# A hybrid decoder layer on eight cores: residual row blocks requested at group 30 of a mixed slot instead of its beginning

### What is the reference?

```python
h = rmsnorm(x, g_mix)
q, k, v, u, qm = split(h @ w_in)                    # 1024 -> 2048 columns
y_attn = dilated windows (128,1), (512,4), (2048,16) with ALiBi, 8 heads of 64,
         merged by their softmax denominators
y_pool = (trailing means over 2/4/8/16 positions - u) @ w_pool * pool_scale
y_mem  = softmax(qm @ km.T / 8) @ vm                # 256 memory tokens, 4 heads
x = x + concat(y_attn, y_pool, y_mem) @ w_out       # residual: reads x again
h2 = rmsnorm(x, g_ffn)
x = x + relu(h2 @ w_ff1)**2 @ w_ff2                 # 1024 -> 4096 -> 1024
return rmsnorm(x, g_final)
```

### What was edited?

The loads of residual row blocks 0 to 2 of block j, for j of 5 and more, are written in the program after the feed-forward matmuls of group 30 of the slot, and no longer ahead of group 0. Block 3 is still requested in the final norm of block j-1, and block 4 is as it was.

```diff
@@ -895,9 +895,6 @@
         def slot_mix(j):
             nxt = j + 1 if j + 1 < NT else None
             first = (j == NHALO)
-            if not first:
-                for tc in range(3):
-                    load_x1(j, tc)
             lag = 3 if first else 2
             at = attn_items(j, lag, 5 if first else 3)
             pool_ops = stage_pool(j)
@@ -909,6 +906,9 @@
             for g in range(n_ff):
                 if ff:
                     ff[g]()
+                if not first and g == 30:
+                    for tc in range(3):
+                        load_x1(j, tc)
                 if first and g == 34:
                     for tc in range(4):
                         load_x1(j, tc)
```

### What did one profiled run look like?

One profiled execution on the slowest core, in us unless ns is written; L12 is line 12 of the kernel. 1 busy time (PEld: TensorE's weight loads), 2 busy tenths in 40 slices (PEclk: granted clock), 3 DMA queues, 4 the chain that ended last, 5 costly groups with the idle time before them and its releaser, 6 DMA issues.

```text
span 1756.1 us, 30507 instructions; the slowest of 8 cores (1715.7 to 1756.1 us)
## 1 busy us (share of the span) xinstructions
PE 1619.6 (92%) x10320; PEld 859.1 (49%) x10320; DVE 995.3 (57%) x1613; ACT 754.8 (43%) x1481; POOL 59.4 (3%) x103
## 2 busy tenths in 40 slices
PE   4896786799999999999999989999899999999897
PEld 2455443454445544554455535554455545554443
DVE  4657454444656556755566555655566565655434
ACT  3427613345235552556245542555145633445112
POOL 2000000000000000000000000000000000000000
PEclk9999898888899999999999999999999999999899
DMA  9999999943553366333734464324633263235243
GB/s 219 240 181 187 165 205 187 178 126 109 180 186 109 121 211 195 141 133 123 230 123 156 145 207 148 144 109 142 248 113 149 100 240 138 97 121 203 108 156 120
DMA packets 67927, 280.68 MB, mean 160 GB/s; under 512 B 6080, under 2 KB 25792, under 8 KB 45120
## 3 DMA queue, kind: packets, MB, share of 16 engines
q1 hardware_dynamic: 37008, 215.19, 36.0%
q0 software_dynamic: 30768, 63.54, 18.5%
HBM read 278.09 MB, written 39.85 MB: 181 GB/s over the span
## 4 chain that ended last, share of the span: by engine, by line
PE 78%; DMA 10%; DVE 5%; issue 3%; ACT 3%; DVEq 0%; SPq 0%; ACTq 0%; POOL 0%; POOLq 0%
PE mm L447 31%; PE mm L869 22%; DMA ring<-wscratch 8%; PE sc L447 7%; PE ob L703 6%; PE sc L675 6%; PE sc L810 3%; PE tp L424 2%; DMA x<-xh 2%; PE mm L810 1%; ACT tmp L400 1%; DVE x L875 1%; DVE hb L414 1%; ACT P L677 1%; DVE x L836 1%
## 5 line engine op out<-in xcount | busy, mean ns | idle before, releaser
L447 PE MATMUL mm<-h2T,ring 128*128 128x512 bf16 x2080 | 498.9, 386 | 23.6 <-DVE qmB L584 11.9
L869 PE MATMUL mm<-ring,aT 128*128 128x512 bf16 x2048 | 487.8, 385 | 26.6 <-DMA ring<-wscratch 17.1
L677 ACT ACTIVATE P<-sc 128x512 bf16<-128x512 f32 x487 | 283.2, 595 | 257.7 <-PE sc L675 242.8
L857 DVE TENSOR_TENSOR aT<-tmp 128x512 bf16<-128x512 f32 x256 | 176.9, 691 | 268.6 <-ACT tmp L856 267.7
L869 PEld LDWEIGHTS mm<-ring,aT 128*128 128x128 bf16 x2048 | 194.4, 99 | 245.8 <-issue 69.7
L447 PEld LDWEIGHTS mm<-h2T,ring 128*128 128x128 bf16 x2080 | 198.0, 99 | 237.2 <-issue 52.1
L856 ACT ACTIVATE tmp<-mm 128x512 f32<-128x512 f32 x256 | 152.8, 597 | 347.1 <-PE mm L447 325.2
L875 DVE TENSOR_TENSOR x<-x,mm 128x512 f32<-128x512 f32 x256 | 174.9, 686 | 163.2 <-PE mm L869 159.0
L686 DVE TENSOR_TENSOR P<-P,E 128x512 bf16<-128x512 bf16 x448 | 185.9, 421 | 65.4 <-ACT P L677 63.8
L703 PE MATMUL ob<-P,Vd 128*128 128x128 bf16 x1792 | 178.0, 223 | 13.0 <-DVE P L686 12.9
L400 ACT ACTIVATE tmp<-x 128x1024 bf16<-128x1024 f32 x80 | 84.5, 1056 | 164.1 <-DVE x L815 77.2
(11 more groups left out here) (99 smaller groups left out, 1213.4 us busy)
## 6 DMA issues: line engine op xcount, KB each, us to landing
ring<-wscratch SPq DMA_DIRECT2D x173, 1024.0 KB, 6.5
wscratch<-w_ff POOLq DMA_DIRECT2D x16, 1024.0 KB, 142.1
out<-x POOLq DMA_DIRECT2D x32, 512.0 KB, 4.5
x<-xh SPq DMA_DIRECT2D x28, 512.0 KB, 20.2
xa<-xh POOLq DMA_DIRECT2D x20, 512.0 KB, 5.3
x<-xh POOLq DMA_DIRECT2D x20, 512.0 KB, 8.6
Vd<-Vd SPq DMA_DIRECT2D x33, 192.0 KB, 5.8
xa<-xh SPq DMA_DIRECT2D x12, 512.0 KB, 14.8
```

Of the source, the lines that this page charges most:

```text
L447: T.op("pe", lambda: nc.tensor.matmul(out_ap, lhsT=l, rhs=r, start=(i == 0), stop=(i == n - 1)), reads=reads, writes=[b_out], mark=(i == n ...
L677: T.op("act", lambda: nc.scalar.activation(out=P_[:], in_=s_, func=AF.Exp, bias=bt.get("bias", 0.0)), reads=[bs_], writes=[bP_])
L857: T.op("dve", lambda: nc.vector.tensor_tensor(out=aT[:, fl, :], in0=rt[:], in1=rt[:], op=ALU.mult), reads=[brt], writes=[b_aT[fl]])
L869: T.op("pe", lambda: nc.tensor.matmul(m_[:], lhsT=aT[:, fl, tc * 128:(tc + 1) * 128], rhs=pf[:, fl % 4, ch * 512:(ch + 1) * 512], start=(f ...
```

### How fast was the old version?

| | |
|---|---|
| time, median of 3 runs (lowest to highest) | 1740.71 us (1736.01 to 1760.82) |
| profiled execution, its own time | 1757.16 us |
| its span, slowest core (core 4) | 1756.1 us |
| spans of cores 0 to 7 | 1718.1, 1729.8, 1727.1, 1715.7, 1756.1, 1744.7, 1734.2, 1721.2 us |
| granted TensorE clock, cores 0 to 7 | 0.979, 0.979, 0.979, 0.982, 0.962, 0.964, 0.976, 0.981 |
| TensorE matmul busy | 1619.6 us (92%) |
| VectorE, ScalarE busy | 995.3 us (57%), 754.8 us (43%) |
| DMA | 280.68 MB; hardware queue 36.0%, software queue 18.5% of 16 engines |

### Did it help?

The edit saved 0.69% of the run time.

The change made the kernel a little faster. Over 15 runs of each, the median is 1729.83 us (before: 1740.18 us); the ratio to the kernel before is 0.9931, with a 95% interval of 0.9908 to 0.9954. The forecast was 1730 us.

A forecast was written before the change was run, and what follows sets the result against it. TensorE, 92% busy, was taken to set the time, so only its waits could be won back: 8 + 3 = 11 us off 1740.7, about 1730 us, 8 in 10 between 1714 and 1745.

The forecast's parts named there:

- TensorE sets the time, and only its waits can be won back: Whole kernel: TensorE is 92% busy, so a gain can come only from its waits.
- Eight microseconds off the waits in the first overlapped slot: Slot at 250 to 350 us: moving the three residual blocks takes 8 us off TensorE's waits of 13.8 and 6.7 us.
- the two reasons given: First overlapped slot: 1.57 MB leaves a stretch with full DMA engines; the awaited ring piece follows the blocks on their queue.
- Eight groups of slack for the piece requested after group 23: At group 30 the moved blocks follow the ring piece of group 23, which has eight groups of slack.
- Three microseconds from four output projections: GpSimd's first block load leaves four of five later output projections, shortening the second w_out wait by 0.75 us each, 3 us.
- The sum: Whole kernel: 8 us from the first overlapped slot plus 3 us from output projections, 11 us off 1740.7.
- The other side: Four slots: blocks leave GpSimd before group 19's ring piece; each 5 us late, no first-slot gain: 1761 us; slower over 2%: 0.03.

### Why was the prediction right, and which part of its sum was not?

**The outcome and its cause.** The kernel went from 1740.18 to 1729.83 us mainly because three 512 KB residual loads of one single block, block 5, no longer stand on SyncE's queue ahead of a 1 MB weight piece that TensorE needs four groups after it is requested. With only block 5's loads moved the kernel took 1731.66 us (0.9965 of the kernel before, 0.9949 to 0.9981), with all others moved and block 5's left it took 1739.67 us (1.0025, 1.0004 to 1.0047). TensorE's wait for that piece, which it needs in group 8 of the slot, fell from 14.1 to 4.6 us (mean of 8 cores). With block 5's loads back ahead of the slot and all others moved it was 16.1 us.

**TensorE sets the time, and only its waits can be won back: right.** Outside of waits for transfers the slots take the same time before and after: from the end of one output projection to the start of the next, 174.9 to 175.0 us for block 6 on all eight cores in the profile after, and on six before (180 us on the two whose clock was lower).

**Eight microseconds off the waits in the first overlapped slot: right in size.** The slot is that of block 5, the first with a feed-forward beside it. The 8 us were picked between two costs of 1.57 MB, 5.4 us at the speed of all engines and 13 us at that of the queue, and meant for two waits, of 13.8 and 6.7 us. Measured: 9.5 us off the first, the wait in group 8, nothing off the second (8.0 us before, 8.1 us after, mean of 8 cores), and 29.5 - 21.9 = 7.6 us off all waits for weight pieces from block 4's output projection to block 5's. With both kernels run on one chip the mean of the eight cores' spans fell from 1725.8 to 1718.8 us, by 7.0 us.

**Its mechanism: one of the two reasons given is the main one, and the size came from the other.** The prediction gave two reasons side by side: a stretch with full DMA engines is relieved of 1.57 MB, and the awaited piece follows the blocks on the same queue. The second is the main one. With block 5's loads at group 4, inside the full stretch but behind the piece, the wait was 4.5 us and the ratio 0.9963 (0.9946 to 0.998), as with only block 5's loads at group 30 (4.4 us, 0.9965). The bytes are then still in the stretch and cost next to nothing in total, so that their cost came out near the gain is in part luck. With them issued early again, but by ScalarE on a queue of its own, the wait was 7.5 us, where it is 14.1 us in one queue and 5.4 us with the loads out of the way; but all waits for weight pieces in that stretch summed to 26.1 us, against 29.5 and 22.0 us, since other pieces came later. How much is the order in the queue and how much the sharing of full engines is therefore not settled. The full engines seem to be the condition that makes the place matter: in the next slot, block 6's loads stood at the same place of the same queue before the change (weight pieces took 6.8 us to land there, the median of one core, and 20.4 us in block 5's), and TensorE waited for no weight piece in the whole slot.

The Trainium skill (DMA: Bandwidth & Descriptors, section on queues, rings and completion order) says that each DMA engine consumes the descriptors of one ring in order, and takes turns, packet by packet, between the queues that have work for it. The measured waits agree with it: 14.1 us with one queue, 7.5 us with two, and not all the way down to 5.4 us. No view here shows the order of the packets.

**Eight groups of slack for the piece requested after group 23, behind which the loads now go out: right, but the wrong piece to look at.** That piece stands ahead of the blocks. The one behind them is requested after group 31 and needed in group 36; on five of eight cores TensorE waited 1.1 to 6.2 us for it, 2.3 us over the eight. With block 5's loads at group 40 this wait was gone on every core, and the mean of the cores' spans was 1715.7 us (1718.8 us with group 30, on another chip; the ratios, 0.9954 and 0.9946, do not tell the two apart).

**Three microseconds from four output projections: wrong.** The step was that a residual load which GpSimd sends during the output projection lengthens TensorE's wait for the second w_out piece, by 0.75 us in each of four; no row gave that size. The load did leave (after the change the blocks of one slot go out at 709.15 us, and nothing follows the store of 811.58 us), and the wait did not: summed over the output projections it was 14.3 us on the slowest core before and 15.6 us after, 10.2 and 9.6 us as the mean of 8 cores. An output projection that waits for nothing takes 14.0 us; what seven of them took above that was 15.2 us before and 13.5 us after (mean of 8 cores), but 15.6 us when the kernel after was run again, and 16.6 us with all loads but block 5's moved. By the mean of the cores' spans the kernel with every load moved was 0.5 us faster than the one with block 5's alone.

**The sum came out at 11 us, and 10.4 us were measured,** though one of its two terms is zero: that it came this close is luck. The slowest core gained more than the mean: on one chip its span fell from 1737.6 to 1728.3 us, by 9.3 us, the mean of the cores by 7.0 us. Each long wait also costs something behind it, which was in no term: the eight matmuls after a wait of 7.64 us took 3.57 us where eight others take 1.89 us, as at the lower of TensorE's two clocks (1.2 and not 2.4 GHz). In the 20 us that held the long wait on core 0 before the change (280 to 300 us) the granted clock was 0.66. Whether that, or the chance of which core meets which wait, makes up the difference was not separated.

**The other side.** The feared case, ring pieces of group 19 coming late in the four slots in which GpSimd now sends three blocks just before them, did not occur: between 670 and 1600 us the only waits of TensorE for weight pieces are those of the output projection. A cost of up to 0.5% for the later blocks' move (ratio 1.0025, 1.0004 to 1.0047, with block 5's left in place) is not confirmed by the kernel with all moved, and stays open. In that run's profile block 5's own slot, with its loads where they were before, was also 2.8 us longer (213.6 against 210.8 us), so the later blocks need not be the cause.

### What carries over to other kernels?

Ask of a prefetch not only whether it is early enough, but which urgent transfer is requested behind it on the same queue, and with how much slack; here 1.57 MB in front of a piece with four groups of slack, on full engines, was 9.5 us of wait on the engine that sets the time. Loads that nothing needs for a long time belong behind the urgent ones. Another queue is the second choice: it took 6.6 of 8.7 us off that wait here, but only 3.4 of 7.5 us off all waits of the stretch. A load without a wait of its own starts as soon as the instruction before it on its queue has been issued, not at the group in which it is written (the three loads written at group 30 went out right behind the weight piece requested after group 23), so its place is the last instruction that does wait.

### What was not expected of the hardware?

Neighbouring cores (0 and 1, 2 and 3, and so on) are unlike in nearly every run, and which of the two is the longer changes from run to run. In 27 runs of the kernel before, the spans of two neighbours differ by 15.6 us on average, in 12 of the kernel after by 14.0 us; cores paired in other ways differ by 8 to 11 us. The view of cores of the profile after, span and granted clock:

```profile
core 4: 1713.1 us, clock 0.979
core 5: 1730.3 us, clock 0.977
core 6: 1706.8 us, clock 0.981
core 7: 1723.8 us, clock 0.981
```

Block 6's slot takes 175.0 us on all four; most of the difference sits in the output projections. In the profile after, what seven of them take above 14 us each is 23.0 us on core 5 and 6.8 us on core 4, 14.9 us on core 7 and 4.6 us on core 6 (of these two, block 5's slot adds 5.1 us). The Trainium skill (HBM Reference, section on the specifications) says that the two cores of a pair share the bandwidth of their HBM. The pattern agrees with it if neighbours are such pairs, but no run here let one core of a pair stand still, so that the partner's traffic lengthens the wait for the second w_out piece is not shown.

The time to issue the same three loads was not constant: SyncE took 1.89 us for them at 253.67 us before the change, and 4.70 us at 331.39 us after it, with full engines in both places. The reason stays open.
